# Reordering a hybrid convolution decoder step: B blocks of the second chunk ahead of the first chunk's convolutions, and three more row tiles transposed by the DMA engines

## The chip, the cores and the metric

The kernel runs on the 8 cores of one Trainium2 chip. Each core computes one prompt sequence (2048 tokens and 16 meta tokens in front of them) and 16 sample sequences of 8 tokens; the cores don't talk to each other. The metric is the device time of the slowest core in microseconds. Engines are TensorE (PE; its weight loads are shown apart as PEld), VectorE (DVE), ScalarE (ACT), GpSimd (POOL) and SyncE (SP), which here only issues DMAs.

## What is computed

The reference, cut to one layer's body:

```python
h = rmsnorm(x, norm_mix_g)
a_val, a_gate, b_gate, c_gate, b_in = split(h @ w_in)          # 5 x 512 columns
u  = a_val * sigmoid(a_gate)
ua = causal_dwconv(u, buf_a, w_conv_a)                          # width 31
ya = silu(head_layernorm(ua + b_conv_a, gn_a_g, gn_a_b)) * beta_a
z  = c_gate * b_in
yb = b_gate * causal_dwconv(z, buf_b, w_conv_b) * beta_b        # width 3
x  = x + concat(ya, yb) @ w_out
h  = rmsnorm(x, norm_ffn_g)
gate, val = split(causal_dwconv(h @ w_up, buf_f, w_conv_f))     # width 3
x  = x + (silu(gate) * val) @ w_down
y  = rmsnorm(x, norm_final_g)
```

## The kernel before

**Stages.** Stage 1 (to about 290 us) runs the mixer over six chunks of tokens: chunk 0 has 272 columns (meta tokens and two row tiles of 128), chunks 1 to 4 have 384 (three row tiles), chunk 5 has two prompt tiles and the sample tile. Stage 2 (to about 632 us, matmuls of lines 1120 and 1160) is the up projection with its convolution and gate for 22 groups of columns; stage 3 (line 1328) is the down projection and the last norm. Both later stages run on the results of all chunks.

**A chunk i in stage 1**, by the names that the order below uses:

- `load_xn`, `sq1`, `root`, `hn1`, `T1`: load three row tiles of x into `xn`, sum of squares on ACT (128x1024, written `128x8x128` in the order), root on ACT and reciprocal on DVE (`128x3`), scaled bf16 rows `hn` on DVE, and the transpose into `hT`: eight PE transposes (line 658) into PSUM bank 2 or 3 and a copy (1024 wide) by ACT or DVE, or, for chunk 4, one DMA transpose issued by SP (line 667, `turn`).
- `stA(i, c)`, c from 0 to 3: group A's projection, two groups of 8 matmuls (line 691) of 272 or 384 columns, a tanh on ACT, one DVE operation that writes `ub`. `halo(i)` copies the last 30 columns of `ub` into the other buffer (POOL, line 524, `128x4x30`). `spread(i)` is 16 SP DMAs of 104 KB (`32x1664`) that rearrange `ub` into `U4` (chunk 1: `V4`), 32 partitions at a time.
- `conv(i, c)`: 32 small matmuls (line 742) out of `U4` into PSUM bank 0 or 1, a copy `yd` by ACT (output `lnbuf`); `center` (line 757), a square on ACT, `stats` (line 764), `ln_root` on ACT (bank 2 or 3), `ln_rec` (the DVE reciprocal), `ln_fin` (DVE, frees the bank, silu on ACT, POOL line 780).
- `stB(i, c)`, "B block": three groups of 8 matmuls (line 691) into the four banks 4 to 7, which the A groups share; two ACT copies into `tmp`; DVE product `z` (line 520); POOL's first tap (line 809); three DVE operations (line 515). `bconv_state` copies the last two columns (POOL, `128x4x2`).
- `stO(i, t)`: the output projection of a row tile (line 855), reads `w_out` and all of `mixT`; `sq2`, `hn2`, `T2` are the second norm; `T2` transposes into `h2T`, which only stage 2 reads.

**What sets the order.** The code adds every operation to a list with its reads, writes, and a rough cost; `Prog.schedule` (line 116) then plays the list engine by engine and takes, on each engine, the first operation in program order that is ready at the modelled time. That order is emitted, with waits; on the chip each engine runs its own list strictly in order. DMAs have a model too: one server for the `u4` DMAs (the spreads) and one for all others, a fixed 2000 ns and an optional `lag` which is added to the modelled landing. These figures change no transfer: they only change what the scheduler holds for ready, so what it puts first.

**The start.** The loads of `wina` (wA0 to 3), chunk 1's x tiles, `winb` (wB0 to wB3) and chunk 2's three x tiles (xn0 to xn2) are issued by POOL in the first 17 us, in this order. SP issues spread(0) and spread(1), 32 DMAs in a row; each DMA of spread(1) waits for the one of spread(0) with its semaphore. `halo(1)` overwrites a buffer that spread(0) reads, so this POOL copy waits for spread(0) to land. The `wout` loads and the residual loads `xo` of chunk 0 wait for the last piece of spread(1). `load_xn(3)` reuses xn0 to xn2, so each of its three DMAs waits for `hn1(2, t)`.

**The buffers of hn.** `next_hn` hands out `hn` buffers from a ring of 3, or of 2 from chunk 4 on: the third lies in a part of `h2T` that chunk 3's second norm writes, in the loop body of chunk 5.

Of the kernel before, what the change touches and what calls it, by code (L numbers as in the profile page):

```python
# [58 lines left out]
class Prog:  # L59
# [57 lines left out]
    def schedule(self, window=100000):  # L117
# [6 lines left out]
        server = [0.0, 0.0]  # L124
# [8 lines left out]
        while len(order) < len(self.ops):  # L133
# [22 lines left out]
            free[e] = t + c  # L156
            if o.dma is not None:
                k = o.dma[:2] == "u4"
                server[k] = max(server[k], t + c) + o.nbytes / self.DMA_RATE[k]
                o.end = server[k] + self.DMA_NS + o.lag  # L160
            else:
                o.end = t + c
# [91 lines left out]
def build(debug=False):  # L254
# [239 lines left out]
    def dma(eng, out, in_, reads=(), writes=(), pool="m", n=4, after=(), lag=0.0):  # L494
        i = dcount.get(pool, 0)
        dcount[pool] = i + 1
        nb = out.shape[0] * fsz(out) * (2 if pool == "u4" else 4)
        op = P.add(eng, lambda e: e.dma_start(out=out, in_=in_), reads=reads, writes=writes, after=after,
                     dma=f"{pool}{i % n}", c=600.0 if eng == "pool" else 450.0, nbytes=nb, name=f"dma {pool}")
        op.lag = lag  # L500
# [215 lines left out]
    def spread(i, after=()):  # L716
        p = i % 2
        U, nm = (U4b, "V4") if i == 1 else (U4, "U4")
        for s in range(4):
            for q in range(4):  # L720
                dma("sp", U[32 * s:32 * s + 32, q].rearrange("p c n -> p (c n)"), ubf[p][32 * q:32 * q + 32, 8 * s:8 * s + 4 * UW],
                    reads=[f"ubh{p}"] + [f"ub{p}_{c}" for c in range(4)], writes=[f"{nm}_{s}{q}"], pool="u4", n=16, after=after)

    def sample_u():
        p = (NCH - 1) % 2
# [152 lines left out]

    def T2(i, t):
        kind, col, nt, row, h = otiles(i)[t]  # L880
        f = turn if i < 2 and nt == 128 else trans
        f(hn_of[(2, i, t)], nt, h2T[:, :, h:h + nt], f"h2_{i}_{t}")


    for t in range(3):
# [1 line left out]
        root(st1, t, t + 1, "st1")  # L887
        hn1(0, t)
        T1(0, t)
    dma("pool", wB[3].rearrange("p k n -> p (k n)"), winb[3], writes=["wB3"], pool="wb", n=4, after=["wA0"], lag=4000.0)  # L890
    load_xn(2, eng="pool", after=["wA0"], lag=5000.0)
    setup_rest()
    for t in range(3):
        sq1(1, t)
# [48 lines left out]
               [f"z{c}" for c in range(4)])  # L943

    for i in range(NCH - 1):
        hn_n["ring"] = 3 if i < 4 else 2
        n2 = i + 2 < NCH
        o1 = i >= 1
        t2 = i >= 2
# [242 lines left out]
    i = NCH - 1  # L1192
    load_xo(i - 1, 0)
    dma("sp", ncao, sa.rearrange("(s t) c -> s (t c)", t=30)[:, 8 * AW:30 * AW], pool="o", after=["U4_33"])
    conv(i, 0)
    conv(i, 1)
    stB(i, 0)
# [300 lines left out]
```

How the kernel before makes its waits and increments, by code:

```python
    def emit_engine(self, eng, e, semobj, final_waits=False):  # L200
        waited = {}
        for op in self.ops:
            if op.eng != eng:
                continue
            for d in op.deps:
                if waited.get(d.sem, 0) < d.val:
                    e.wait_ge(semobj[d.sem], d.val)
                    waited[d.sem] = d.val
            ins = op.fn(e)
            if op.sem is not None:
                ins.then_inc(semobj[op.sem], 16 if op.dma is not None else 1)
        if final_waits:
            for name, v in self.final_dma.items():
                k = ("dma", name)
                if waited.get(k, 0) < v:
                    e.wait_ge(semobj[k], v)
```

## Time and profile before

| | us |
|---|---|
| three runs | 801.7, 803.47, 801.24; median 801.7 |
| the profiled execution, whole | 802.8 |
| its span on the slowest core (core 2) | 801.3 |
| spans of the 8 cores | 798.1 to 801.3 |
| PE busy | 763.6 (95%) |
| DVE / ACT / POOL busy | 561.4 (70%) / 403.9 (50%) / 214.6 (27%) |
| chain that ended last: PE / DMA / DVE | 87% / 3% / 3% |

How to read it: the profile lists busy time of each engine, the chain of work that ended last, and for each wait what released it. PE's 95% is an average over 800 us; of its 38 us without work some 12 stand in one place, between 40 and 60 us, and the granted TensorE clock is below 1 (full speed) only at the start, around that place and at the end.

### The profile page before, as it was taken

What the parts mean: (1) busy time and instruction counts of PE and PEld (TensorE: products, weight loads), DVE (VectorE), ACT (ScalarE), POOL (GpSimd) and SP (SyncE); (2) the same over time, 40 slices, a digit from 0 to 9 for tenths busy, and PEclk for the clock granted to TensorE, in tenths of its full rate; (3) what the DMA queues carried; (4) which work ended last, traced back from release to release, by engine and by line L of the source; (5) the groups of instructions that cost most, each with busy time, mean ns of one, the idle gap of its engine ahead of it and who ended that gap; (6) DMA issues with size and microseconds to landing.
All of it is one profiled execution on the core that took longest, in us unless ns stands there. A gap on an engine that the chain in (4) does not pass through costs nothing.

```text
span 801.3 us, 14995 instructions; the slowest of 8 cores (798.1 to 801.3 us)
## 1 busy us (share of the span) xinstructions
PE 763.6 (95%) x4895; PEld 398.6 (50%) x4952; DVE 561.4 (70%) x640; ACT 403.9 (50%) x642; POOL 214.6 (27%) x281
## 2 busy tenths in 40 slices
PE   5949999999999999999999999999999999999996
PEld 3636555555565644444445445445445444444443
DVE  5524878878786876789899999999999805223233
ACT  4315898496756576565645555555555403111112
POOL 7002210303321311354444434434434400000000
PEclk9988999999999999999999999999999999999998
DMA  8998755694796873131221221311311463532211
GB/s 190 166 245 160 163 131 180 140 260 78 213 171 202 145 185 130 34 59 32 43 48 31 50 41 30 59 32 30 57 30 29 108 159 103 213 106 106 80 75 58
DMA packets 39555, 87.50 MB, mean 109 GB/s; under 512 B 18579, under 2 KB 19091, under 8 KB 39334
## 3 DMA queue, kind: packets, MB, share of 16 engines
q1 hardware_dynamic: 31844, 57.43, 24.9%
q0 software_dynamic: 7488, 28.84, 21.2%
q8 instruction: 41, 0.67, 0.4%
q14 instruction: 36, 0.29, 0.1%
q10 hardware_dynamic: 146, 0.27, 0.1%
HBM read 80.90 MB, written 19.71 MB: 126 GB/s over the span
## 4 chain that ended last, share of the span: by engine, by line
PE 87%; DMA 3%; DVE 3%; issue 3%; ACT 2%; POOL 1%; SPq 0%; DVEq 0%; ACTq 0%; POOLq 0%
PE ps L1120 35%; PE ps L1328 19%; PE ps L691 15%; PE ps L855 8%; PE ps L742 4%; PE ps L1160 3%; DMA arena<-wina 2%; DVE arena L515 2%; DMA arena<-arena 1%; ACT arena L511 1%; PE ps L1352 1%; PE ps L658 1%; DVE arena L527 1%; PE ps L764 1%; PE ps L757 1%
## 5 line engine op out<-in xcount | busy, mean ns | idle before, releaser
L1120 PE MATMUL ps<-arena 128*128 128x512 bf16 x1375 | 304.8, 378 | 2.8 <-DVE arena L515 0.7
L511 ACT ACTIVATE arena<-arena 128x168 f32<-128x168 f32 (+8 forms) x224 | 155.7, 700 | 231.7 <-DVE arena L520 132.3
L515 DVE SCALAR_TENSOR_TENSOR arena<-ps,arena 128x1020 f32<-128x1020 f32 (+2 forms) x200 | 234.6, 1192 | 17.3 <-ACT arena L511 8.8
L515 DVE SCALAR_TENSOR_TENSOR arena<-arena 128x168 f32<-128x168 f32 (+11 forms) x217 | 186.9, 867 | 46.1 <-POOL arena L809 26.5
L1120 PEld LDWEIGHTS ps<-arena 128*128 128x128 bf16 x1408 | 135.5, 97 | 162.8 <-issue 1.6
L691 PE MATMUL ps<-arena 128*128 128x384 bf16 (+1 forms) x960 | 159.1, 324 | 2.1 <-DVE arena L524 1.0
L1328 PE MATMUL ps<-arena 128*128 128x512 bf16 x689 | 151.2, 379 | 0.8
L520 POOL TENSOR_TENSOR arena<-arena 128x1020 bf16<-128x1020 f32 (+2 forms) x88 | 118.1, 1343 | 112.4 <-DVE arena L515 86.1
L511 ACT ACTIVATE arena<-ps,arena 128x1020 f32<-128x1020 f32 (+2 forms) x112 | 109.5, 987 | 50.9 <-PE ps L1120 50.6
L520 DVE TENSOR_TENSOR arena<-ps,arena 128x512 f32<-128x512 f32 (+4 forms) x99 | 60.6, 617 | 100.6 <-PE ps L1328 81.8
L691 PEld LDWEIGHTS ps<-arena 128*128 128x128 bf16 x960 | 92.5, 99 | 60.5 <-issue 8.6
L1328 PEld LDWEIGHTS ps<-arena 128*128 128x128 bf16 x704 | 68.9, 98 | 82.8
L511 ACT ACTIVATE arena<-ps 128x20 f32<-128x20 f32 (+4 forms) x162 | 72.2, 449 | 69.5 <-PE ps L691 52.3
L527 DVE RECIPROCAL arena<-arena 128x1 f32<-128x1 f32 (+3 forms) x57 | 63.3, 1114 | 43.7 <-ACT arena L511 43.7
L855 PE MATMUL ps<-arena 128*128 128x512 bf16 (+1 forms) x279 | 63.0, 379 | 0.7 <-issue 0.2
L511 ACT ACT_TABLE_LOAD x41 | 52.6, 1283 | 19.2 <-DVE arena L515 13.0
L524 POOL COPY arena<-arena 128x64 f32<-128x64 f32 (+3 forms) x80 | 18.8, 235 | 138.7 <-DVE arena L515 84.1
L742 PE MATMUL ps<-arena 128*32 128x384 bf16 (+2 forms) x768 | 33.2, 318 | 12.4 <-DMA arena<-arena 12.0
L855 PEld LDWEIGHTS ps<-arena 128*128 128x128 bf16 (+1 forms) x288 | 27.1, 97 | 32.8 <-issue 1.1
L780 POOL TENSOR_SCALAR arena<-arena 128x384 bf16<-128x384 f32 (+1 forms) x24 | 18.6, 777 | 76.0 <-ACT arena L511 75.9
L809 POOL TENSOR_SCALAR arena<-arena 128x384 f32<-128x384 f32 (+2 forms) x24 | 19.4, 810 | 50.9 <-DVE arena L520 48.0
L742 PEld LDWEIGHTS ps<-arena 128*32 128x32 bf16 x768 | 19.9, 98 | 23.9 <-issue 16.4
(45 smaller groups left out, 239.9 us busy)
## 6 DMA issues: line engine op xcount, KB each, us to landing
arena<-xp SPq DMA_DIRECT2D x26, 512.0 KB, 6.4
arena<-wup POOLq DMA_DIRECT2D x22, 512.0 KB, 6.3
arena<-arena SPq DMA_DIRECT2D x96, 104.0 KB, 4.2
x2d<-arena SPq DMA_DIRECT2D x17, 512.0 KB, 4.5
arena<-x2d SPq DMA_DIRECT2D x17, 512.0 KB, 6.9
yp<-arena SPq DMA_DIRECT2D x15, 512.0 KB, 2.6
arena<-wdn POOLq DMA_DIRECT2D x11, 512.0 KB, 6.2
arena<-xp POOLq DMA_DIRECT2D x6, 512.0 KB, 24.4
```

What stands on the lines that cost most here:

```text
L511: P.add("act", lambda e: e.activation(out=out, in_=in_, func=func, **kw), reads=reads, writes=writes, after=after, c=c - 60.0, table=TABLE ...
L515: P.add("dve", lambda e: e.scalar_tensor_tensor(out=out, in0=in0, scalar=scalar, in1=in1, op0=op0, op1=op1), reads=reads, writes=writes, c ...
L520: P.add(eng, lambda e: e.tensor_tensor(out=out, in0=in0, in1=in1, op=op), reads=reads, writes=writes, c=c, name=name)
L524: P.add(eng, lambda e: e.tensor_copy(out=out, in_=in_), reads=reads, writes=writes, c=c, name=name)
L527: P.add("dve", lambda e: e.reciprocal(out=ap, in_=ap), reads=keys, writes=keys, c=100.0 + 6.4 * fsz(ap), name="recip")
L691: ins = e.matmul(ps[:, b, 0:n], lhsT=wt[:, k, off:off + 128], rhs=hT[p][:, k, 0:n], start=(k == 0), stop=(k == 7))
L742: ins = e.matmul(ps[32 * q:32 * q + 32, b, 0:n], lhsT=L[:, 32 * c + 8 * q + m, :], rhs=U[:, q, c, m:m + n], start=(m == 0), stop=(m == 7), ...
L809: P.add("pool", lambda e: e.tensor_scalar(out=ac, in0=zb[:, c, 0:fw], scalar1=w[0], scalar2=1.0, op0=ALU.mult, op1=ALU.mult), reads=[f"z{c ...
L855: ins = e.matmul(ps[0:nt, b, 0:512], lhsT=mixT[p][:, k, col:col + nt], rhs=w_out[:, k, 512 * hf:512 * hf + 512], start=(kk == 0), stop=(kk ...
L1120: ins = e.matmul(ps[:, b, :], lhsT=wv[:, k, 128 * gv:128 * gv + 128], rhs=h2T[:, k, c0:c0 + 512], start=(k == 0), stop=(k == 7))
L1160: ins = e.matmul(ps[:, b, 138 * gv:138 * gv + 138], lhsT=wv[:, k, 128 * gv:128 * gv + 128], rhs=h2T[:, k, c0:c0 + 138], start=(k == 0), st ...
L1328: ins = e.matmul(ps[:, b, :], lhsT=actT[:, k, col:col + 128], rhs=wd_slice(k, hf)[0], start=(k == 0), stop=(k == NJ - 1))
```

## The change

Seven edits. Five are to figures of the scheduler's model: a DMA issued by POOL is held to land no earlier than 8500 ns plus its bytes; the spread of chunk 0 gets a lag of 13500 ns; the lag of wB3 goes from 4000 to 500 ns and that of chunk 2's x tiles from 5000 to 4500 ns. The other edits: `T2` of chunk 2 uses the DMA transpose (`turn`) for its three row tiles, as chunks 0 and 1 do; the `hn` ring stays at 3 in chunk 4's loop body, and becomes 2 ahead of the tail that handles chunk 5.

```diff
@@ -156,7 +156,7 @@
             free[e] = t + c
             if o.dma is not None:
                 k = o.dma[:2] == "u4"
-                server[k] = max(server[k], t + c) + o.nbytes / self.DMA_RATE[k]
+                server[k] = max(server[k], t + c, 0.0 if e != "pool" else 8500.0) + o.nbytes / self.DMA_RATE[k]
                 o.end = server[k] + self.DMA_NS + o.lag
@@ -719,7 +719,7 @@
-                    reads=[f"ubh{p}"] + [f"ub{p}_{c}" for c in range(4)], writes=[f"{nm}_{s}{q}"], pool="u4", n=16, after=after)
+                    reads=[f"ubh{p}"] + [f"ub{p}_{c}" for c in range(4)], writes=[f"{nm}_{s}{q}"], pool="u4", n=16, after=after, lag=13500.0 if i == 0 else 0.0)
@@ -878,7 +878,7 @@
         kind, col, nt, row, h = otiles(i)[t]
-        f = turn if i < 2 and nt == 128 else trans
+        f = turn if i < 3 and nt == 128 else trans
@@ -887,8 +887,8 @@
-    dma("pool", wB[3].rearrange("p k n -> p (k n)"), winb[3], writes=["wB3"], pool="wb", n=4, after=["wA0"], lag=4000.0)
-    load_xn(2, eng="pool", after=["wA0"], lag=5000.0)
+    dma("pool", wB[3].rearrange("p k n -> p (k n)"), winb[3], writes=["wB3"], pool="wb", n=4, after=["wA0"], lag=500.0)
+    load_xn(2, eng="pool", after=["wA0"], lag=4500.0)
@@ -943,7 +943,7 @@
-        hn_n["ring"] = 3 if i < 4 else 2
+        hn_n["ring"] = 3
@@ -1192,6 +1192,7 @@
     dma("sp", ncao, sa.rearrange("(s t) c -> s (t c)", t=30)[:, 8 * AW:30 * AW], pool="o", after=["U4_33"])
+    hn_n["ring"] = 2
     conv(i, 0)
```

What the new figures do to the order, at the places the prediction speaks of.

**PE around the first convolutions.** Names: line 691 with 272 columns is work of chunk 0, with 384 of chunk 1 or later; line 742 are convolutions of chunk 0 (32 matmuls each), 757 and 764 their centering and statistics. Before:

```order
L691 MATMUL ps<-arena 128x272 x72
L742 MATMUL ps<-arena 32x272 x32
L691 MATMUL ps<-arena 128x384 x8
L742 MATMUL ps<-arena 32x272 x32
L691 MATMUL ps<-arena 128x384 x8
L691 MATMUL ps<-arena 128x272 x24
L691 MATMUL ps<-arena 128x384 x32
L757 MATMUL ps<-lnbuf 128x272 x2
```

The same place after:

```order
L691 MATMUL ps<-arena 128x272 x96
L691 MATMUL ps<-arena 128x384 x56
L742 MATMUL ps<-arena 32x272 x64
L757 MATMUL ps<-lnbuf 128x272
L691 MATMUL ps<-arena 128x384 x8
L757 MATMUL ps<-lnbuf 128x272
L764 MATMUL ps<-lnbuf 128x272
```

The 24 matmuls of B block (0, 3), which needs wB3, and 56 of chunk 1 (blocks (1, 0), (1, 1) and the first group of (1, 2)) now stand ahead of the first convolution; before, none of these 80 did.

**ACT at the same place.** `arena<-ps 128x272` and `128x384` are copies of B blocks, `lnbuf` the copies and squares of the convolutions, `arena<-arena 128x8x128` the sums of squares of an x tile, `128x3` their root. Before:

```order
L511 ACTIVATE arena<-ps 128x272 x6
L511 ACTIVATE lnbuf<-ps 128x272
L511 ACTIVATE arena<-ps 128x384
L511 ACTIVATE lnbuf<-ps 128x272
L511 ACTIVATE arena<-ps 128x272
L511 ACTIVATE arena<-arena 128x8x128
L511 ACTIVATE arena<-ps 128x272
L511 ACTIVATE arena<-arena 128x8x128 x2
L511 ACTIVATE arena<-ps 128x384
L511 ACTIVATE arena<-arena 128x3
```

After:

```order
L511 ACTIVATE arena<-ps 128x272 x8
L511 ACTIVATE arena<-ps 128x384
L511 ACTIVATE arena<-arena 128x8x128
L511 ACTIVATE arena<-ps 128x384
L511 ACTIVATE arena<-arena 128x8x128
L511 ACTIVATE arena<-ps 128x384
L511 ACTIVATE arena<-arena 128x8x128
L511 ACTIVATE arena<-arena 128x3
L511 ACTIVATE arena<-ps 128x384 x2
L511 ACTIVATE lnbuf<-ps 128x272 x2
```

Chunk 2's square sums and root now stand ahead of the first `lnbuf` copy, between copies of chunk 1's B blocks; before, two `lnbuf` copies stood ahead of them.

**ACT some rows later, after.** `arena<-ps 128x8x128` is the copy of one of chunk 2's transposed tiles, `arena<-arena 128x8x128` now a square sum of chunk 3, `arena<-arena 128x272` a silu of the first two convolutions:

```order
L511 ACTIVATE arena<-ps 128x8x128
L511 ACTIVATE arena<-arena 128x8x128
L511 ACTIVATE arena<-ps 128x8x128
L511 ACTIVATE arena<-arena 128x272 x2
L511 ACTIVATE arena<-ps 128x8x128
L511 ACTIVATE lnbuf<-ps 128x272 x2
L511 ACTIVATE arena<-ps 128x384
```

In the order before, chunk 3's first square sum stands behind all of these.

**SP in the loop body of chunk 4.** `arena<-xp` are residual loads, `nca` an output, `32x1664` the spread of chunk 5. The piece of the difference:

```order
 L498 DMA arena<-xp 128x1024
 L498 DMA x2d<-arena 128x1024 x3
-L498 DMA arena<-xp 128x1024 x2
+L498 DMA arena<-xp 128x1024
+L667 DMA_TRANSPOSE arena<-arena 128x8x128
+L498 DMA arena<-xp 128x1024
+L667 DMA_TRANSPOSE arena<-arena 128x8x128 x2
 L498 DMA nca<-arena 128x632
 L498 DMA arena<-arena 32x1664 x16
```

Three transposes were added ahead of the output `nca` and of the spread of chunk 5. On PE three groups of 8 transposes (line 658) are gone around chunk 4's B blocks, on ACT the three copies that followed them. On SP at the start, the first load of chunk 3's x tiles now stands ahead of `gb2` (`arena<-g`) and of the residual loads of chunk 0; on POOL the first taps of B blocks (0, 2), (0, 3), (1, 0) and (1, 1) stand ahead of the copy of `halo(1)`, and the four `wout` loads right behind it.

## Rows read from the trace of the kernel before

**Rows 1.** Waits of PE up to 320 us: total, times, longest, in us

```profile
PE ps L742 <- DMA arena<-arena: 12.0, 1, 12.0
PE ps L597 <- DMA arena<-g: 3.3, 1, 3.3
PE ps L658 <- DVE arena L515: 3.0, 3, 1.6
```

**Rows 2.** Timeline of PE: start, duration, what, idle before; 24 to 108 us

```profile
24.86 23.75 PE L691 MATMUL ps<-arena 128*128 128x272 bf16 x176
60.66 2.00 PE L742 MATMUL ps<-arena 128*32 128x272 bf16 x32 [12.04 <-DMA arena<-arena]
62.59 2.74 PE L691 MATMUL ps<-arena 128*128 128x384 bf16 x8
65.26 1.45 PE L742 MATMUL ps<-arena 128*32 128x272 bf16 x32
...
77.79 1.47 PE L691 MATMUL ps<-arena 128*128 128x384 bf16 x8
...
82.68 1.11 PE L742 MATMUL ps<-arena 128*32 128x272 bf16 x32 [0.32 <-DVE arena L515]
...
105.04 3.18 PE L855 MATMUL ps<-arena 128*2 128x512 bf16 x14
```

**Rows 3.** Stretches: us, busy PE, PEld, DVE, ACT, POOL, clock, DMA share, GB/s

```profile
24.86:48.61 23.75, 23.75 (x178) 17.10 (x176) 13.33 (x23) 4.75 (x11) 1.27 (x3) 1.00 1.03 193
48.61:60.66 12.05, 0.01 (x2) 0.03 (x2) 0.00 (x0) 0.40 (x1) 0.02 (x1) 0.65 1.04 246
60.66:105.04 44.38, 43.50 (x420) 26.82 (x420) 28.56 (x41) 32.73 (x58) 10.71 (x17) 0.94 0.68 143
105.04:125.60 20.56, 20.31 (x164) 10.57 (x165) 16.95 (x17) 16.86 (x25) 2.31 (x3) 1.00 0.66 181
```

**Rows 4.** POOL's timeline, 14 to 73 us

```profile
14.48 0.53 POOL L498 DMA_DIRECT2D arena<-winb  x1 [0.85 <-DMA arena<-wina]
15.05 1.79 POOL L498 DMA_DIRECT2D arena<-xp  x3
...
60.64 0.28 POOL L524 COPY arena<-arena 128x120 bf16<-128x120 bf16 x1 [14.37 <-DMA arena<-arena]
...
71.24 0.59 POOL L498 DMA_DIRECT2D arena<-wout  x1
```

**Rows 5.** DMA issues at 14.3, 16.4, 67.8, 69.3, 74.6, 104 us: KB, us to landing

```profile
arena<-winb POOLq DMA_DIRECT2D x1, 768.0 KB, 33.4
arena<-xp POOLq DMA_DIRECT2D x1, 512.0 KB, 42.7
arena<-g SPq DMA_DIRECT2D x1, 512.0 KB, 6.4
arena<-xp SPq DMA_DIRECT2D x1, 512.0 KB, 9.8
arena<-wout POOLq DMA_DIRECT2D x1, 512.0 KB, 19.2
arena<-xp SPq DMA_DIRECT2D x1, 512.0 KB, 3.7
```

**Rows 6.** ACT's timeline, 69 to 84 us: square sum, its read, table, copy, silu

```profile
69.44 1.05 ACT L511 ACTIVATE arena<-arena 128x1024 bf16<-128x1024 f32 x1
70.38 0.19 ACT L511 ACTIVATION_READ_ACCUMULATOR arena<-arena 128x1 f32 x1
...
74.11 1.28 ACT L511 ACT_TABLE_LOAD   x1
...
79.86 1.02 ACT L511 ACTIVATE arena<-ps 128x1024 bf16<-128x1024 bf16 x1 [0.85 <-PE ps L658]
...
83.91 0.61 ACT L511 ACTIVATE arena<-arena 128x272 f32<-128x272 f32 x1
```

**Rows 7.** DVE's timeline, 77 to 83 us: an hn, a reciprocal, an end of LayerNorm

```profile
77.55 1.28 DVE L515 SCALAR_TENSOR_TENSOR arena<-arena 128x1024 bf16<-128x1024 f32 x1
...
79.84 1.85 DVE L527 RECIPROCAL arena<-arena 128x272 f32<-128x272 f32 x1
...
82.04 0.49 DVE L515 SCALAR_TENSOR_TENSOR arena<-ps,arena 128x272 f32<-128x272 f32 x1
```

**Rows 8.** SP's issues: start, us in total, count

```profile
216.31 1.53 SPq L498 DMA_DIRECT2D arena<-xp  x2
231.47 0.34 SPq L498 DMA_DIRECT2D nca<-arena  x1
236.29 10.38 SPq L498 DMA_DIRECT2D arena<-arena  x16
```

**Rows 9.** The eight DMA transposes: ns of issue min/median/max; us to landing

```profile
L667 SPq DMA_TRANSPOSE arena<-arena x8: 1234/1555/3880, 134.3 to 176.9; - x8
...
DMA to landing us min/median/max: 3.9/6.1/7.5
```

**Rows 10.** PE's timeline, 228 to 256 us

```profile
228.51 0.61 PE L658 MATMUL ps<-arena 128*128 128x128 bf16 x8
228.96 4.06 PE L691 MATMUL ps<-arena 128*128 128x384 bf16 x24
...
255.61 1.06 PE L742 MATMUL ps<-arena 128*32 128x256 bf16 x32
```

## The prediction

> **What bounds the kernel now.** I read the busy shares first, then what PE waits for, then its timeline around the longest wait. PE is busy for 95% of the span. Up to 320 us it has one long wait [rows 1]: 12.0 us in one piece for a DMA out of and into the arena; the next are 3.3 and 3.0 us in total, at the start. The timeline places it [rows 2]: line 691 runs without a gap from 24.86 to 48.61, then nothing until the first convolution at 60.66, which reads all 16 pieces of spread(0). In the gap DVE, ACT and POOL stand still as well, while the DMA engines are full (share 1.04 at 246 GB/s, clock 0.65) [rows 3]. So here the end is set by transfers, and PE has nothing else at the head of its list. Behind the gap PE is again the bound: 43.50 busy of 44.38 us, then 20.31 of 20.56 [rows 3]. Saved PE time there moves everything behind it, unless another engine or a transfer is at its limit. ACT is the one to watch: 32.73 of 44.38, then 16.86 of 20.56.
>
> The gap has a second price. Behind it PE runs at the lower of its two clock levels: the convolution takes 2.00 us where a later one of the same size takes 1.11, the eight 384-column matmuls 2.74 where later ones take 1.47, the next convolution 1.45 against 1.11 [rows 2]. That is 0.89 + 1.27 + 0.34 = 2.5 us.
>
> **Part 1, the B blocks.** Ahead of the first convolution now stand one B block of chunk 0 (24 matmuls of 272 columns) and 7 groups of 8 with 384. At the pace of rows 2 (23.75 us for 176 matmuls of both widths; a group of 384 shows 1.47 for itself, of which some 0.15 overlaps with the next, so 1.31) the seven take 9.2 us. A 272 group goes by columns: 1.31 x 272 / 384 = 0.93, three are 2.8. Sum 12.0 us, from 48.6 to 60.6. The spread lands where it did, at 60.6, because no DMA ahead of it moves: SP's and POOL's lists are the same up to there. So the gap closes almost exactly: **-12.0 us**, and with it the slow stretch: **-2.5 us**.
>
> Do these blocks have what they need? wB3 is issued at 14.48 [rows 4] and lands 33.4 us later [rows 5], at 47.9, against 48.6 when PE asks. A core that is a microsecond ahead would wait about one, but has the same landing of the spread ahead of it, so it loses nothing. The hT of chunk 1 was complete long before. Banks 4 to 7 must be drained: ACT and DVE are idle there, and POOL's first taps no longer stand behind the halo(1) copy, which waited 14.37 us for the spread [rows 4]; the order puts four of them ahead of it.
>
> What is new on ACT: chunk 2's three square sums now stand between the copies of the B blocks. The third x tile is issued at about 16.3 and lands 42.7 us later [rows 4, 5], at 59.0. Behind it on ACT: 1.24 for the sum, 1.28 for the table, 0.3 for the root [rows 6], so ACT is free at 61.9, and copies two B results and then the first convolution, which is ready at 61.8. That copy is done at 63.1, the centering waits for it while PE would be ready at 62.9: 0.5 us lost.
>
> Then the LayerNorm chain. DVE makes three hn (1.2 each, from 62.5 to 66.5) and one product ahead of the two reciprocals (1.85 each, spaced 1.8) [rows 7]: the bank of convolution (0, 2) is free at 71.0, PE is there at 70.5: 0.6 lost. On ACT a square sum of chunk 3 stands ahead of one transposed copy and two silus. Its load can be issued when hn1(2, 0) is done, at about 64.3; alone a load lands in 3.7 us, a 512 KB one beside others in 6.4 [rows 5]; I take 5.5, since only the tail of spread(1) is in flight, so 69.8. From there: sum 1.24, copy 1.02, table 1.28, silus 1.1, copy 1.02 [rows 6], and the copy of convolution (0, 2) is done at 75.9. PE, after its own work (convolution (0, 3) and a B group), is at 74.9: 1.2 lost with latencies. New waits together 2.3, call them 2.6; the 0.9 us that PE stood idle there before (44.38 - 43.50) is replaced by them. Net **+1.7 us**.
>
> The last check is wout. It was issued at 71.24 to 74.67, the last landed 19.2 us later, at 93.9 [rows 4, 5], 22.7 after the first issue. It can now go when V4 is complete, at about 67, so 67 + 22.7 = 89.7. The first output projection was at 105.04 [rows 2], now 105.0 - 12.0 - 2.5 + 1.7 = 92.2. It fits with 2.5 us to spare; since more loads share that time I put **+0.5 us** (0 to 3) for it. The spread of chunk 2 keeps its distance: two more groups of line 691 stand ahead of the convolution that reads it.
>
> **Part 2, the transposes.** Each took 0.61 us for eight matmuls and moved its follower by 0.45 [rows 10]: three are **-1.3 us** on PE, which is gapless there. ACT loses three copies of 1.02 [rows 6], which cost nothing and help little. What is added is on SP: three issues of 1.2 to 3.9 us, landing in 3.9 to 7.5 [rows 9]: 3.7 to 11.6 us of SP. Queued behind them are the nca output at 231.47 and the spread of chunk 5 at 236.29; SP's issue ahead ends at 217.8 [rows 8], so 13.6 us are free even for the longest. All three hn are ready early, as the third buffer ends the wait of the third row tile. The reader of h2T is stage 2, over 50 us later. The convolution that the spread feeds is at 255.61 [rows 10], 9 us after the last issue. Cost zero, from 0 to 1.
>
> The trace has an SP issue of a transpose at 1.2 to 3.9 us against 0.34 us for the plain nca transfer on the same queue [rows 8, 9]. The Trainium skill says, in "Advanced Engine Details and Errata", section X-Bar Transpose (TRN2), that "TRN2 transpose DMAs are as fast as regular DMAs". By that rule the SP cost would be about 1 us for three; by the rows up to 11.6. The sum is the same either way, because both fit in the idle 13.6 us; the row is what would matter in a fuller queue.
>
> **The sum.** -12.0 - 2.5 + 1.7 + 0.5 - 1.3 = -13.6 us. The profiled execution was 802.8 us whole with a span of 801.3; the median of the runs is 801.7. I take the difference off the median: **788.1 us** (span about 787.7). Known uncertainty of the terms: the new waits 0.5 to 5, wout 0 to 3, transposes -1.3 to +1, the clock term 1.5 to 2.5. That makes 785 to 792.
>
> **Rivals.**
>
> *ScalarE's list takes the place of the wait.* Behind the gap ACT had 32.7 us of work in 44.4. Some 6 us of it now happens before 60.66, and 26.7 remains for 30 us, 89%. In its list a square sum waits for an x tile that is itself loaded late. If that load takes 9.8 us, as the residual load issued at 69.3 did beside others [rows 5], it lands at 74 and everything behind slips by 4.3; another 2 us go if the same happens to the next chunk's tiles. 788.1 + 4.3 = 792.4, up to 794.4. For it: the order as shown, and the 89%. Against it: between 105 and 125 ACT was at 82% with PE at 99% [rows 3].
>
> *The loads behind the gap are now too close together.* gb2, four x tiles, two residual tiles and wout all want the time from 64 to 90. If wout lands 3 to 4 us later than I hold, the output projection waits that long: 791.5. In rows 3 the DMA share is 1.03 and 1.04 ahead of 60.66 and 0.68 behind it, so there is room. The Trainium skill, "DMA: Bandwidth & Descriptors", section Issuing engines are not separate DMA queues, holds that DMAs issued by POOL and SP share the same 16 DMA engines and interleave, so that POOL's wout would be slowed by SP's loads; by it this rival is the better founded one, at the same 791.5.
>
> *Given back.* PE comes 13 us earlier to places where transfers or ACT have no slack, and little is left: 800, within 0.3% of before. This needs a second wall at a fixed time. None shows: the next spreads hang on PE's own results.
>
> *Slower.* One mechanism could do it: the load of chunk 3's first x tile stands on SP ahead of gb2 and of chunk 0's residual tiles, and its square sum on ACT ahead of the copies PE waits for. Each microsecond it lands after 69.8 holds PE by one. The gain of 13.6 is gone if it lands after 83.4, 19 us after its issue, and for slower by more than 0.3% it takes 21.5: 804 us or more. Loads of this size took 3.7 to 9.8 us on this queue; POOL's early ones, in a full queue, took up to 42.7 [rows 5].
>
> **How the numbers follow.** Forecast (785 to 791.3) 0.63; ScalarE's list (791.3 to 795.5) 0.17; crowded loads (790.5 to 792) 0.10; better than 785, where later order happens to help, 0.04; given back 0.04; slower 0.02. A measurement of this kernel can tell about 0.3% (2.4 us) from no change. Faster 0.94, same 0.04, slower 0.02. The range for 8 in 10: 785 to 795.
>
> **What would show it.** In the trace after: no PE wait of over 2 us at the first convolution, which starts at 60 to 62 us and takes 1.1, not 2.0; clock 1.00 from 48 to 61. ACT's root of chunk 2 at about 60 to 62, PE at the second centering pair near 76, the first output projection at 91 to 93. Wrong on part 1 if the square sum of chunk 3 waits for its load beyond 71. Wrong on part 2 if the spread of chunk 5 starts later after the convolutions ahead of it than before. Wrong as a whole if stage 2 starts less than 10 us earlier.

## The result, and the profile after

The changed kernel takes 799.6 us (median of 8 runs, 798.0 to 801.2), the kernel before 802.8 us in the runs beside it (8 runs, 801.2 to 803.8). The ratio is 0.9964, with a 95% interval from 0.9953 to 0.9975: 2.9 us are won (802.8 x 0.0036), where 13.6 were forecast, and the forecast of 788.1 and its range of 785 to 795 are missed by far. A few executions, among them one each of the first, third and seventh kernel below, fell into a slower state of the chip, which shows a lower clock on one die, and are left out of all times and ratios. The profiled execution was 799.3 us whole with a span of 797.8. The rows below are those of its slowest core, core 7. Before, core 7 was the fastest (798.1), so a difference of milestones is taken here against the span of all cores.

First the span and granted clock of the cores at either end, after and then before:

```profile
core 3: 789.3 us, clock 0.995
...
core 7: 797.8 us, clock 0.992
```

```profile
core 2: 801.3 us, clock 0.986
...
core 7: 798.1 us, clock 0.990
```

Before, the eight lie 3.2 us apart (798.1 to 801.3). After, it is 8.5 us (789.3 to 797.8), and 8.3 as a mean of the eight executions. The fastest core won 8.8 us, the slowest 3.5, and the device time is the slowest core's. From the first matmul of the second stage on, every core of every profiled execution here takes the same 508.7 to 508.9 us, so all differences arise in the first 290 us.

PE's timeline after (start, duration, what, count, idle before), to be held against rows 2:

```profile
24.72 35.77 PE L691 MATMUL ps<-arena 128*128 128x272 bf16 x256
60.42 2.04 PE L742 MATMUL ps<-arena 128*32 128x272 bf16 x64
...
69.88 1.11 PE L742 MATMUL ps<-arena 128*32 128x272 bf16 x32 [0.58 <-DVE arena L515]
...
74.27 0.65 PE L757 MATMUL ps<-lnbuf 128*128 128x272 f32 x2 [0.27 <-ACT lnbuf L511]
...
88.14 0.41 PE L757 MATMUL ps<-lnbuf 128*128 128x384 f32 x1 [0.77 <-ACT lnbuf L511]
...
97.14 0.66 PE L764 MATMUL ps<-lnbuf 128*128 128x384 f32 x1 [5.61 <-ACT lnbuf L511]
97.78 8.01 PE L855 MATMUL ps<-arena 128*2 128x512 bf16 x24
```

The gap is gone: 256 matmuls run through to the first convolution, which starts at 60.42 without a wait, and two convolutions together take 2.04. Up to 77 us the times on this core are within 2 us of those that the prediction put. Then a wait of 5.61 us for ScalarE appears, of which the kernel before has nothing, and the first output projection (line 855) starts at 97.78 instead of 92.2. Its 24 matmuls take 8.01 us; on a core without such a wait they take 5.45 (shown further down). Between 79.27 and 80.74 PE also pauses for 1.47 us without a wait of the program; the last section comes back to such pauses.

ACT's timeline after, with what ScalarE waited for:

```profile
68.44 1.06 ACT L511 ACTIVATE arena<-arena 128x1024 bf16<-128x1024 f32 x1 [0.89 <-DMA arena<-xp]
...
83.27 1.06 ACT L511 ACTIVATE arena<-arena 128x1024 bf16<-128x1024 f32 x1 [4.26 <-DMA arena<-xp]
...
95.38 1.06 ACT L511 ACTIVATE arena<-arena 128x1024 bf16<-128x1024 f32 x1 [6.14 <-DMA arena<-xp]
...
96.43 0.56 ACT L511 ACTIVATE lnbuf<-ps,arena 128x384 fp32r<-128x384 f32 x1
```

The three long activations are the square sums of chunk 3's row tiles 0, 1 and 2. Tile 0 came at 68.4, close to the forecast 69.8. Tiles 1 and 2 came at 83.2 and 95.3. Their sums stand in ScalarE's list ahead of things that PE needs; behind the last stands the centered square of chunk 1's second LayerNorm half (0.56 us), which the matmul at 97.14 reads. PE waits for a 0.56 us instruction, and that instruction for a load it has nothing to do with.

The chain that ended last names the load (start, us, what):

```profile
71.50 23.79 DMA arena<-xp
```

And the issues of 58 to 75 us on this core, with KB each and the median us to landing:

```profile
arena<-xp SPq DMA_DIRECT2D x5, 512.0 KB, 22.7
arena<-wout POOLq DMA_DIRECT2D x4, 512.0 KB, 18.6
```

With g, ten transfers of 512 KB are issued within 10 us (before, such an x load took 3.7 to 9.8 us [rows 5], and chunk 3's three tiles 7.2 to 11.1 on the eight cores). The stretch of transfers as a whole ends hardly earlier than before: chunk 3's third tile landed at 94.2 to 96.7 on the eight cores before and at 89.9 to 95.3 after, while the first output projection moved from 102.4 to 105.3 forward to 92.4 to 97.8. The stretches after, with columns as in rows 3:

```profile
72.00:84.00 12.00, 10.26 (x82) 5.95 (x70) 7.83 (x11) 7.36 (x14) 1.77 (x4) 1.00 1.02 166
84.00:96.00 12.00, 6.76 (x87) 3.74 (x85) 1.02 (x2) 5.55 (x11) 0.98 (x2) 1.00 0.80 198
96.00:100.00 4.00, 2.86 (x7) 1.03 (x8) 1.01 (x1) 3.95 (x7) 0.00 (x0) 0.52 0.00 1
100.00:106.00 6.00, 6.00 (x28) 1.98 (x30) 6.00 (x8) 4.25 (x6) 0.28 (x1) 0.75 0.01 3
```

The DMA engines are full (1.02, then 0.80) while PE has 6.76 of 12 us. Then all is landed at once and they have nothing to do (0.00). The granted clock, 1.00 up to 96, is 0.52 and 0.75 behind the wait: the lower of the two levels (1.2 against 2.4 GHz) came back at another place. It did so on all eight cores, with a mean of 0.56 to 0.81 during these matmuls.

Two more places. First chunk 4's first norm, which the DMA engines transpose in both kernels. PE and SP after:

```profile
167.12 2.76 PE L691 MATMUL ps<-arena 128*128 128x384 bf16 x16 [1.41 <-DMA arena<-arena]
```

```profile
145.39 9.84 SPq L498 DMA_DIRECT2D arena<-arena  x16
155.42 0.42 SPq L498 DMA_DIRECT2D arena<-xp  x1
155.94 4.44 SPq L667 DMA_TRANSPOSE arena<-arena  x2
160.58 0.42 SPq L498 DMA_DIRECT2D arena<-xs  x1
161.11 1.23 SPq L667 DMA_TRANSPOSE arena<-arena  x1
```

The last transpose is issued behind the 16 pieces of spread(3) and two loads, and PE, earlier than before, waits 1.41 us. All eight cores show such a wait, from 0.5 to 1.7 us; before, none does. Second, the added transposes of chunk 2 on SP:

```profile
208.53 1.26 SPq L667 DMA_TRANSPOSE arena<-arena  x1
...
210.71 12.54 SPq L667 DMA_TRANSPOSE arena<-arena  x2
```

These rows are core 6's. Two issues occupy SP for 12.5 us here (2.01 and 10.38), up to 16.8 on other cores, where rows 9 have 1.2 to 3.9 for one.

### The profile page after: what moved, and what is told of

The parts are those of the page before. It is cut to its first block, busy times and chain, and to the rows that moved or that the text cites. A ratio compares the mean times of both kernels' runs of the same rounds, so it can differ in the third digit from the quotient of the medians.

```text
span 797.8 us, 15010 instructions; the slowest of 8 cores (789.3 to 797.8 us)
## 1 busy us (share of the span) xinstructions
PE 765.2 (96%) x4928; PEld 396.5 (50%) x4928; DVE 562.6 (71%) x640; ACT 401.6 (50%) x639; POOL 215.9 (27%) x281
## 4 chain that ended last, share of the span: by engine, by line
PE 82%; DMA 8%; SPq 3%; issue 2%; ACT 2%; DVE 1%; POOL 0%; DVEq 0%; ACTq 0%; POOLq 0%
PE ps L1120 36%; PE ps L1329 19%; PE ps L691 13%; PE ps L855 7%; DMA arena<-arena 3%; DMA arena<-xp 3%; SPq L498 3%; PE ps L742 3%; PE ps L1160 3%; DMA arena<-wina 2%; ACT arena L511 1%; PE ps L1353 1%; DVE arena L515 1%; PE ps L658 1%; SPq L667 1%
## 5 line engine op out<-in xcount | busy, mean ns | idle before, releaser
L691 PE MATMUL ps<-arena 128*128 128x384 bf16 (+1 forms) x960 | 157.1, 322 | 5.2 <-issue 1.5
L527 DVE RECIPROCAL arena<-arena 128x1 f32<-128x1 f32 (+3 forms) x57 | 63.1, 1114 | 59.1 <-ACT arena L511 59.0
L511 ACT ACTIVATE arena<-ps 128x20 f32<-128x20 f32 (+4 forms) x159 | 69.0, 440 | 70.7 <-PE ps L691 50.8
L855 PE MATMUL ps<-arena 128*128 128x512 bf16 (+1 forms) x288 | 67.2, 390 | 0.0
L524 POOL COPY arena<-arena 128x64 f32<-128x64 f32 (+3 forms) x80 | 18.6, 233 | 121.7 <-DVE arena L515 63.4
L780 POOL TENSOR_SCALAR arena<-arena 128x384 bf16<-128x384 f32 (+1 forms) x24 | 21.3, 892 | 79.4 <-ACT arena L511 77.0
L742 PE MATMUL ps<-arena 128*32 128x384 bf16 (+2 forms) x768 | 31.4, 310 | 1.7 <-issue 1.2
## 6 DMA issues: line engine op xcount, KB each, us to landing
arena<-xp POOLq DMA_DIRECT2D x6, 512.0 KB, 23.8
```

Of the source, the lines that this page charges most:

```text
L511: P.add("act", lambda e: e.activation(out=out, in_=in_, func=func, **kw), reads=reads, writes=writes, after=after, c=c - 60.0, table=TABLE ...
L527: P.add("dve", lambda e: e.reciprocal(out=ap, in_=ap), reads=keys, writes=keys, c=100.0 + 6.4 * fsz(ap), name="recip")
L691: ins = e.matmul(ps[:, b, 0:n], lhsT=wt[:, k, off:off + 128], rhs=hT[p][:, k, 0:n], start=(k == 0), stop=(k == 7))
L742: ins = e.matmul(ps[32 * q:32 * q + 32, b, 0:n], lhsT=L[:, 32 * c + 8 * q + m, :], rhs=U[:, q, c, m:m + n], start=(m == 0), stop=(m == 7), ...
L780: P.add("pool", lambda e: e.tensor_scalar(out=mixT[i % 2][:, c, 0:n], in0=r, scalar1=prm[:, PBA + c:PBA + c + 1], scalar2=1.0, op0=ALU.mul ...
L855: ins = e.matmul(ps[0:nt, b, 0:512], lhsT=mixT[p][:, k, col:col + nt], rhs=w_out[:, k, 512 * hf:512 * hf + 512], start=(kk == 0), stop=(kk ...
```

## The experiments

All kernels leave what is computed as it is; the fourth adds dummy matmuls, whose results are overwritten. Times are medians, and each ratio is to the kernel before, run beside that kernel. Where an edit moves instructions in the finished order, it uses a small helper called once after the planner: `_mv(P, which, ref)` takes the named operations out of the list and puts them right ahead of `ref` (or behind it, with `after=True`).

The theory at the start: the DMA engines are crowded from 68 to 95 us, and ScalarE's list hands the delay to PE. **First**, ScalarE's list alone is changed:

```
+    _mv(P, lambda x: _is(x, "act", ("junk", "st1_1"), 3) or _is(x, "act", ("junk", "st1_2"), 3),
+        lambda x: _is(x, "act", ("st1_0", "st1_1", "st1_2"), 1))
```

> The changed kernel with one move on ScalarE alone: the square sums of chunk 3's second and third x tile stand right ahead of their root, no longer ahead of the square and copies that the first LayerNorms of chunk 1 need. Theory A (the third x tile's load, 20 to 24 us from issue to landing, holds ScalarE's in-order list and through it PE for 2.1 to 5.6 us, and on some cores the lower clock follows): the PE wait ahead of the statistics of chunk 1 is gone on every core, the spread between cores shrinks from 8.5 us to about 4, time 790 to 794 us. Theory B (the crowded transfers set the time whoever waits for them, so the wait moves to the output projection or the root behind it): the load still lands at 90 to 95, a wait of 3 to 5 us appears at or behind the first output projection, time 797 to 800. Theory C (the kernel is bound later, by a fixed second wall): 798 to 800 although the wait is gone.

Measured: 792.8 us, ratio 0.9886 (0.9867 to 0.9905), slowest core 791.3 in the profiled run. The wait ahead of the statistics is gone on every core, and behind it a smaller one for wout shows on five of them (1.4 to 2.8 us), here on core 7:

```profile
89.93 7.13 PE L855 MATMUL ps<-arena 128*2 128x512 bf16 x24 [2.06 <-DMA arena<-wout]
```

So 6.3 us come back (0.9964 to 0.9886, of 802) by two instructions of 1.24 us in another place. The loads didn't come earlier in a way that could explain it: the third tile lands at 89.1 to 93.3 on the eight cores here, at 89.9 to 95.3 in the changed kernel. The distance between the cores shrank less than expected, from 8.3 to 6.8 us. **Second**, ScalarE's list stays and the two loads go first on SP:

```
+    _mv(P, lambda x: x.eng == "sp" and x.seq == 0 and x.w in (("xo0",), ("gb2",), ("zs_h",), ("xo1",)),
+        lambda x: _is(x, "sp", ("xn2",), 1), after=True)
```

> The changed kernel with one move on SP alone: the loads of chunk 3's second and third x tile stand ahead of the second norm's gain, the sample halo and chunk 0's residual tiles, so they are issued at about 65.5 and 67 us, ahead of the wout loads of POOL. No byte is saved. Theory A: they land at 72 to 80 us instead of 83 to 95, ScalarE's wait is gone, time 790 to 794 us. Theory B (all transfers between 64 and 92 us take their time in any order): the residual tiles and wout land late instead, to 97, and the output projection waits 3 us or more, time 796 to 800. Theory C: 798 to 800.

Measured: 793.1 us, 0.9900 (0.9876 to 0.9924). The same from the other side: the tiles land at 68.6 to 73.9, the wait for ScalarE is gone, and the last pieces of wout and of the residual tiles land at 87.1 to 91.4. **Third**, both edits together:

> Both moves together, on ScalarE and on SP. Theory A: no more than the better of the two, 790 to 793 us, since either takes the wait away. Theory B: no better than 796.

Measured: 793.1 us, 0.9894 (0.9878 to 0.9911). The two cure one cause, and do not add up. Behind this, core by core: with both, the first output projection starts at 89.2 to 91.4 on all cores; after the change alone at 92.4 to 97.8.

**Fourth**, the clock. The kernel before, with 70 dummy matmuls put into its gap, which write the bank that the first convolution then overwrites:

```
+    P.ops.insert(k, Op("pe", filler, None, 100.0, None, 0, "filler"))
```

> The kernel before with 70 matmuls of 384 columns put into the gap ahead of the first convolution, into the bank that this convolution then overwrites; nothing is moved and no wait is removed. It prices the clock term by itself: with the gap filled (about 11.5 of 12 us), the convolution behind it should take 1.1 us and the next group 1.5, not 2.0 and 2.7. Prediction's own term: 2.5 us less than before, 800.2 against 802.7. If the saved clock is taken back by a wait behind it (ScalarE, the landing of chunk 2's tiles): no change, within 0.5 us.

Measured: 799.5 us, 0.9976 (0.9966 to 0.9986). Core 7 of the kernel before, and then of this one:

```profile
58.77 2.01 PE L742 MATMUL ps<-arena 128*32 128x272 bf16 x32 [10.71 <-DMA arena<-arena]
```

```profile
46.95 11.54 PE L1523 MATMUL ps<-arena 128*128 128x384 bf16 x70
59.59 1.11 PE L742 MATMUL ps<-arena 128*32 128x272 bf16 x32 [1.10 <-DMA arena<-arena]
60.64 1.47 PE L691 MATMUL ps<-arena 128*128 128x384 bf16 x8
```

The convolution takes 1.11 instead of 2.01, the eight matmuls 1.47, and the next convolution 1.11: together the 2.5 us of the sum. From the first convolution to the first output projection it is 41.9 us on three cores and 42.0 to 43.8 on the other five; before, it was 43.6 to 44.5. The medians are 42.3 and 44.3, so about 1.9 us of the 2.5 are left at the output projection, and 1.9 (0.0024 of 802) in the device time. Part of the rest goes into waits further on; core 2 for instance waits 1.29 us for ScalarE at 96.67, which it did not before. Filling a gap with useless work made this kernel faster.

**Fifth and sixth**, each part of the change alone (the one without `f = turn if i < 3`, the other with that and the third buffer only):

> Part 1 alone: the scheduler's five figures as in the changed kernel, the third chunk's second norm transposed by PE as before (the hn ring stays 3 in chunk 4's body, as changed). By the prediction the transposes are worth 1.3 us of PE time, and the cores' distance between chunks 4 and 5 in the changed kernel was 1.4 us shorter: so 1.3 to 1.4 us slower than the changed kernel, about 1.8 us faster than before. If the DMA transposes are hidden only in part or disturb the spread of chunk 5, the difference to the changed kernel is 0 to 0.5 us.

> Part 2 alone: the kernel before with the third chunk's second norm transposed by the DMA engines and the ring of three hn buffers. Prediction's term: 1.3 us faster than before, ratio 0.998; the distance on PE from the first convolution of chunk 4 to that of chunk 5 falls from 46.05 to about 44.7 us. Rival: SP's three issues or the spread of chunk 5 eat it, ratio 0.999 to 1.001.

Measured: blocks alone 798.2 us, 0.9957 (0.9941 to 0.9973). It was expected 1.3 to 1.4 us above the whole change (0.9964), and is level with it within the intervals. Transposes alone 801.8 us, 1.0000 (0.9984 to 1.0016). PE does win what was forecast: from convolution (4, 0) to (5, 0) it is 44.66 us in place of 46.05, 1.4 less, on every core. But it does not reach the time of the slowest core. SP of core 0 with the transposes alone:

```profile
215.34 1.26 SPq L667 DMA_TRANSPOSE arena<-arena  x1
216.85 0.63 SPq L498 DMA_DIRECT2D arena<-xp  x1
217.57 18.65 SPq L667 DMA_TRANSPOSE arena<-arena  x2
236.32 0.99 SPq L498 DMA_DIRECT2D nca<-arena  x1
237.56 10.60 SPq L498 DMA_DIRECT2D arena<-arena  x16
```

Two transposes hold SP for 18.65 us (9.38 and 9.11), beside weight loads of the second stage, and both DMAs behind them are later than in rows 8 (231.47 and 236.29), though PE is earlier. Yet no PE instruction waits for them on any core of this execution: convolution (5, 0) starts without a wait. What differs from core to core are PE's pauses without a wait of the program (last section). From convolution (2, 0) to the second stage, core 0, which has none, takes 163.9 us, and the others up to 167.8 with pauses of 0.7 to 2.15; before, the same stretch took 165.5 without pauses and up to 167.1 with pauses of up to 1.6. The mean over the cores is 1.1 us less, the worst core 0.7 more.

**Seventh**, on top of the third, the wait for wout: gb2 and two residual tiles are held until the third of wout's four pieces has landed. (A third `_mv`, not shown, puts them later in SP's list.)

```
+    wo = [x for x in P.ops if x.w == ("wo2",)]
+    for x in P.ops:
+        if x.eng == "sp" and x.seq == 0 and x.w in (("gb2",), ("xo1",), ("xo2",)):
+            x.all.append(wo[0])
```

> The kernel of e3 with the second norm's gain and chunk 0's two large residual tiles loaded only when the third wout tile has landed, 1.5 MB less beside the wout loads. What is left of the crowding theory after e1 to e3 is a PE wait of 1.2 to 2.8 us for wout at the first output projection. If crowding sets it, wout lands 2 us or more earlier, the wait is gone and the time is 1.5 to 2.5 us under e3 (ratio to before 0.987 or less). If wout's own queue sets its landing, the wait stays and the time is that of e3, or later if the residual tiles now come late.

Measured: 792.7 us, 0.9897 (0.9882 to 0.9913). The last piece of wout takes 15.5 to 18.6 us to land on the eight cores, in the third kernel 20.4 to 23.3, and the wait for it is gone on every core; the time is that of the third. Core 7:

```profile
90.35 5.45 PE L855 MATMUL ps<-arena 128*2 128x512 bf16 x24
96.98 2.79 PE L742 MATMUL ps<-arena 128*32 128x384 bf16 x64 [1.18 <-DVE arena L515]
```

PE now waits 1.18 us for VectorE one step further, on all eight cores. **Eighth**, chunk 4's transposes are put ahead of the two loads on SP:

```
+    _mv(P, lambda x: x.eng == "sp" and x.seq == 3 and x.w in (("xn1",), ("xn2",)),
+        lambda x: _is(x, "sp", ("hT0_2",), 0, "turn"), after=True)
```

> The kernel of e7 with SP's three DMA transposes of chunk 4 (first norm) ahead of the two x tile loads that stood between them. On most cores PE waits 1.0 to 1.7 us for these transposes ahead of chunk 4's first A group, which the kernel before never did: a second wall, set by the end of spread(3) on SP. Expected: the wait falls by about 0.9 us (two issues of 0.42 us), time 0.5 to 0.9 us under e7. If the transposes' own landing of 5 to 6 us is the wall, less than 0.3 us changes.

Measured: 791.1 us, 0.9867 (0.9855 to 0.9880), the fastest kernel of the study, and 2.4 us below the seventh where 0.5 to 0.9 were expected. SP of core 7, to be held against the second rows of SP above:

```profile
131.92 9.84 SPq L498 DMA_DIRECT2D arena<-arena  x16
141.85 4.11 SPq L667 DMA_TRANSPOSE arena<-arena  x3
146.12 0.46 SPq L498 DMA_DIRECT2D arena<-xp  x1
```

All three are issued in 4.1 us right behind the spread, and PE's wait for them is gone on all cores, which was 0.8 to 1.6 us on six of them in the seventh. Yet in the profiled execution the cores fall into two groups, 783.3 to 784.3 (1, 3, 5, 7) and 789.1 to 789.3 (0, 2, 4, 6); the other three executions don't show these groups (one has 786.3 to 788.8 on all eight). One part of the difference on core 6 is this:

```profile
244.10 0.56 PE L747 MATMUL ps<-arena 128*32 128x128 bf16 x23
248.24 0.38 PE L747 MATMUL ps<-arena 128*32 128x128 bf16 x9 [3.58 <-issue]
```

A pause of 3.58 us between two matmuls of one block, in which the program has no wait. The other cores of the group at 789 have 1.3 to 1.9 us of it; of those at 783 to 784 one has 1.1, the others none. SP is held by the two transposes of chunk 2 for 14.5 to 17.0 us in the group at 789, 12.2 to 14.4 in the other, but no PE wait hangs on it. The group at 789 is behind by 1.6 us or more already at convolution (2, 0) (115.5 to 117.2 against 112.8 to 113.9).

**Ninth**: what are the DMA transposes worth at all? The seventh kernel with all eleven tiles transposed by PE (the planner then places a few neighbours anew too):

```
-        if i == 4:
-            turn(hn_of[(1, i, t)], nt, hT[i % 2][:, :, col:col + nt], f"hT{i % 2}_{t}")
-            return
...
-        f = turn if i < 3 and nt == 128 else trans
+        f = trans
```

> e7_residuals_after_wout (793.85, ratio 0.9897) with all eleven tiles that the DMA engines transpose in it (chunk 4's first norm, the second norm of chunks 0, 1 and 2) transposed by TensorE, so that SP issues no transpose at all. Theory (the transposes are worth what they take off TensorE, 1.4 us for three tiles by the stretch from convolution (4,0) to (5,0), less what their time on SP gives back at the two places seen): 11 x 0.47 = 5.1 us more TensorE work, less the 1.0 to 1.6 us wait for chunk 4's tiles, which goes: 797.4 to 798, ratio 0.994 to 0.995. Rival (the time on SP costs as much as the transposes save, as the ratio 1.0000 of the kernel with three more of them alone hints): within 1 us of e7, 793 to 795.

Measured: 793.3 us, 0.9903 (0.9887 to 0.9920): the rival. PE has 4.3 us more to do than in the seventh (767.9 against 763.6 us busy on the slowest cores), and the time of the slowest core is the same. The fastest and the median core do lose 5.0 and 3.4 us (table below). Its lowest and its highest core:

```profile
core 5: 788.6 us, clock 0.998
...
core 7: 792.4 us, clock 0.996
```

They lie 3.8 us apart, against 7.1 in the seventh. From convolution (2, 0) to the first matmul of the second stage, this kernel takes 166.7 us on each of the eight cores. The eighth takes 161.1 to 162.5 on cores 1, 3, 5 and 7, which is 4 to 6 us less, about what 11 x 0.47 = 5.2 promises, and 163.4 to 164.9 on the other four. That all eight cores are alike isn't the transposes' absence alone: the fourth kernel has eight DMA transposes, and the same stretch takes 165.4 us on each of its eight cores. What these two kernels share is that PE has no pause of the kind just shown.

A table of the fastest, the median and the slowest of the eight cores, each a mean over the executions. The line of the kernel before is from the executions beside the first to the fourth kernel; those beside the fifth to the eighth gave 796.7, 798.1 and 800.1.

| kernel | fastest | median | slowest core | ratio |
|---|---|---|---|---|
| before | 796.4 | 797.9 | 800.1 | 1 |
| after | 789.8 | 794.1 | 798.1 | 0.9964 |
| blocks alone | 789.6 | 793.0 | 796.4 | 0.9957 |
| transposes alone | 794.8 | 797.3 | 800.1 | 1.0000 |
| sums late | 784.1 | 787.6 | 790.9 | 0.9886 |
| second (loads first) | 784.5 | 787.8 | 792.0 | 0.9900 |
| third (both moves) | 785.8 | 788.5 | 791.6 | 0.9894 |
| fourth (gap filled) | 794.2 | 796.1 | 798.2 | 0.9976 |
| seventh | 784.0 | 787.4 | 791.9 | 0.9897 |
| eighth | 784.8 | 787.1 | 789.4 | 0.9867 |
| no DMA transposes | 789.0 | 790.8 | 791.8 | 0.9903 |

## Why the prediction was wrong

**What held.** The gap closed as worked out: PE ran through from 24.72 to 60.42 on core 7, the spread had landed, wB3 was there. On cores 4 and 6 it was not: PE waited 2.21 and 1.87 us for it, and since the spread had landed at 58.5 and 59.1, ahead of the first convolution at 62.1 and 60.6, most or all of that wait was lost, against the prediction's "it loses nothing". The clock term of 2.5 us was measured by itself at the instructions behind the gap; 1.9 of it reached the device time. ScalarE's root of chunk 2 came at 60.5, the second pair of centerings at 74.3 (forecast near 76), convolution (0, 2) waited 0.58 (forecast 0.6). The first square sum of chunk 3 had its tile at 68.4 (69.8). The transposes took 1.4 us off PE (forecast 1.3).

**The step that failed: the term "new waits", +1.7 us.** It followed ScalarE's list to convolution (0, 2) and stopped, so the term lacked the largest wait. The list has two more square sums of chunk 3, and their loads were given no landing time. The price was in the text, in the rival on ScalarE's list, as "another 2 us go if the same happens to the next chunk's tiles". It was 5.61 us on core 7, and 2.1 to 4.4 on the others. The landing time behind it was wrong: the 5.5 us of the sum held for the first tile (5.2), but the rival's 9.8 us, from a row of one load among few, did not for the others; measured 14.5 and 23.8 us. The row that was near was the 19.2 us of wout in rows 5, which was used for wout alone. By counting, it could be had: ten transfers of 512 KB are 5.2 MB, which take 21 us at the highest rate in rows 3 (246 GB/s) and 27 at the 193 before the gap, so that the last of them, counted from 63 us on, lands at 84 to 90; measured 96.6, since the rates there were 166 and 198 GB/s. The mean share of 0.68 behind the gap, which the prediction read as room, was a mean over 44 us; the change pushes these loads into 10 of them.

**The clock came back.** No case had a second slow stretch. Behind the new wait, 24 matmuls took 8.01 us against 5.45: another 2.6 us on core 7. Both together, 8.2 us, are most of the 10 that the slowest core misses. That the wait is the cause is shown from two sides: with it removed by ScalarE's list or by the order of the loads (first to third), the ratio falls from 0.9964 to 0.9886, 0.9900 and 0.9894, which is 5 to 6 us, to 793; the wait for wout that then shows (up to 2.8 us) keeps the rest.

**A second wall.** By its number the rival *Given back* (800 us, chance 0.04) came closest, and its "None shows" was false at two places. The transfers behind the gap are one: they end at nearly the time they did before. The transposes of chunk 4 are the other: they stand on SP behind spread(3) and loads, with the old place just late enough for PE. Moved ahead of the loads, the wait of 0.5 to 1.7 us is gone and the ratio falls by 2.4 us (0.9897 to 0.9867, of 802), more than the wait itself. This is the slowest core alone: in the table the median core gains 0.3 us and the fastest none, from three and four executions, so that the size of the gain stays open. This wall was no part of the change, and shows only when PE is early.

**The transposes' SP time.** "3.7 to 11.6 us" was three times one issue of rows 9. Measured: 13.8 to 19.9 us for three, over all cores of the changed kernel and of the one with the transposes alone. Rows 9 were taken from 134 to 177 us, and these stand beside the weight loads of the second stage. With it the free 13.6 us are used up, and the state copy and spread(5) can come late. The sum had -1.3 for this part; measured alone, 1.0000 with an interval of 1.3 us to either side. The delay of SP is not what takes the gain there, as no PE wait hangs on it in either profiled execution. It reached PE on two cores of all that were profiled, core 0 of the first kernel and core 7 of the third, where the two transposes held SP for 20.3 and 22.5 us and convolution (5, 0) waited 1.13 and 2.03 us. What the traces show instead are pauses of PE of up to 2.15 us that differ from core to core, so that a typical core gains and the slowest doesn't (over the twelve executions the fastest core wins 1.9 us, the median 0.8, the slowest nothing). That the transposes cause the pauses is not shown. Two kernels that bear on it, the eighth with these three behind spread(5) and with them on PE, have no measured time. What is measured is that all eleven are worth 0.5 us in the seventh kernel (0.9897 against 0.9903, well within the intervals) and 2.9 us in the eighth, for 5.2 us of PE work.

**One core for eight.** The working took one profiled core, and the forecast was a time of the slowest. Waits for transfers differ from core to core (2.06 to 5.61 us at the same matmul), and so do the pauses. Work on PE is the same on all: 166.7 us on each of eight cores in the ninth kernel, 165.4 in the fourth. Both parts of the change set the cores apart, from 3.8 or less to 6.9 us (blocks alone) and 5.3 (transposes alone): in the table the change wins 6.6 us on the fastest core and 2.0 on the slowest. Four cores of the eighth kernel's profiled execution, at 783 to 784, beat the forecast's 787.7; the other four, at 789, do not. The pauses and the time up to convolution (2, 0) account for most of that distance; why they fall on these cores stays open.

**The range and the signs.** The range of 785 to 792 was narrower than its own terms: with all of them at their upper bounds the sum comes to 796 or more. The sign "wrong as a whole" (second stage less than 10 us earlier) came true, since it starts at 280.5 to 288.9 where it was 289.3 to 292.4. The sign for part 1 looked at the first square sum of chunk 3 only, which was in time; the next two were not. The sign for part 2 came true on core 5 alone: counted from convolution (4, 0), spread(5) was issued 27.3 us later there and 25.8 to 26.4 on the others, against 26.7 before.

**The rule on queues.** The traces agree here with the Trainium skill, "DMA: Bandwidth & Descriptors", section Issuing engines are not separate DMA queues: POOL's wout and SP's loads took 18.6 and 22.7 us to land side by side, and with 1.5 MB of SP's loads held back (seventh) the last wout piece took 15.5 to 18.6 us instead of 20.4 to 23.3. The prediction gave this rival 0.10 and let it act on wout alone.

The Trainium skill, "Advanced Engine Details and Errata", section X-Bar Transpose (TRN2), says that transpose DMAs are as fast as regular ones. For the landing no run compares equal sizes; beside the weight loads the three of the transposes-alone kernel (256 KB each, core 0) landed in 13.5, 23.0 and 14.3 us, the 512 KB residual load issued between them in 15.8. What the prediction drew from it, some 1 us of SP for three, fails: the measurement is 12.3 to 18.65 us of SP for two, where that residual load held SP for 0.63 us and the 16 pieces of a spread for 9.8 to 13.7.

## What to carry to other kernels

After closing a gap that waits for transfers, list every transfer issued behind it up to the next milestone with its bytes, divide by a rate from the trace, and give each its landing time in order; then follow each in-order list (ScalarE's too) past every instruction that waits for one of them. An early square sum, cheap and for a much later reader, is best placed right ahead of its reader, not ahead of what the bound engine needs. Read all eight cores: the gain must show on the slowest, and one core's trace doesn't tell which that will be.

## What was not expected of the hardware

- A 512 KB load took 3.7 us at 104 us [rows 5] and 23.8 us among ten in 10 us, though its issue on SP took only 0.4 us.
- DMA transposes on SP took 4.1 us for three at 142 us and 4.4 for two at 156 us, but 12.0 to 22.5 us for two between 203 and 237 us, over all kernels that have them there, beside the weight loads of the second stage.
- PE paused for 0.8 to 3.6 us inside one block of matmuls (line 747) with no wait in the program, on 3 to 7 of the eight cores in the kernel before, the changed one, the seventh and the eighth; shorter and similar pauses stand at lines 658, 691 and 742. The trace does tell what comes in just ahead. The DMA view of core 6 of the eighth kernel, from 244.6 to 248.3 us, has in it:

```profile
q8 instruction: 1, 0.02, 1.6%
```

  This is one 16 KB packet of the instruction queue, from 245.85 to 246.78, and PE goes on at 248.24. In the eleven traces there are 83 pauses of 0.5 us or more between 60 and 292 us, and every one ends 1.0 to 1.6 us after such a packet has ended, while only 17 or 18 of these packets come in the 232 us of a core. So in all likelihood PE waits there for the next piece of its program. Why a packet comes late is not shown: the kernel with no DMA transposes has no such pause, but neither has the fourth, which has eight of them.
- The lower clock level came back behind short waits too: 0.52 and 0.75 behind the one of 5.61 us, and with the sums late 7.13 us for the 24 matmuls behind one of 2.06 (core 7), where they take 5.45 at the full clock. Not behind each: after 2.44 us on core 0 of the same execution and 2.09 us on core 3 of the second kernel the matmuls ran at the full clock.
